# The differential mixer in 32 row steps through all heads

**Profile.** The page is one execution under the profiler, slowest core; times in us unless marked ns, Lnnn a source line. Parts: engine busy times, 40 slices in busy tenths (PEclk is TensorE's granted clock), DMA queues, the critical chain, the costliest instruction groups (busy, mean ns, idle before and its releaser), DMA issues.

```text
span 2479.2 us, 24631 instructions
## 1 busy us (share of the span) xinstructions
PE 2358.9 (95%) x10286; PEld 1866.8 (75%) x10286; DVE 832.0 (34%) x1503; ACT 643.4 (26%) x805; POOL 1141.7 (46%) x430
## 2 busy tenths in 40 slices
PE   8999999999999899999999999999987789999998
PEld 6656888887777678888878788888764447788887
DVE  6566100004465440000164400000597875100003
ACT  2222322222222222222222222122232342322221
POOL 4213554453422455545446455454435663554453
PEclk9999999999999999999999999999998988999999
DMA  5112322221221122222223232222120101322221
GB/s 195 51 57 85 119 93 94 102 83 71 95 75 51 51 102 102 96 91 94 94 99 109 70 117 102 102 90 97 60 102 18 51 34 52 119 86 101 102 73 63
DMA packets 32366, 213.91 MB, mean 86 GB/s; under 512 B 3584, under 2 KB 4736, under 8 KB 9216
## 3 DMA queue, kind: packets, MB, share of 16 engines
q1 hardware_dynamic: 32256, 212.34, 23.9%
HBM read 210.23 MB, written 2.10 MB: 86 GB/s over the span
## 4 chain that ended last, share of the span: by engine, by line
PE 87%; DVE 10%; issue 1%; ACT 0%; POOL 0%; DMA 0%; DVEq 0%; SPq 0%; ACTq 0%
PE bank L805 17%; PE bank L806 16%; PE bank L807 16%; PE bank L849 9%; PE bank L851 9%; PE bank L850 9%; PE bank L836 3%; DVE fY L1701 3%; PE bank L1029 2%; PE bank L1010 1%; PE bank L841 1%; PE bank L912 1%; PE bank L1091 1%; DVE fL L1453 1%; PE bank L1136 1%
## 5 line engine op out<-in xcount | busy, mean ns | idle before, releaser
L636 POOL TENSOR_TENSOR wlo<-raw,whi 128x2048 fp32r<-128x2048 f32 (+4 forms) x184 | 849.4, 4619 | 435.6 <-ACT whi L392 435.6
L805 PE MATMUL bank<-XH,whi 128*128 128x512 f32 x1832 | 727.3, 397 | 17.2 <-DVE fz L1687 10.1
L806 PE MATMUL bank<-XL,whi 128*128 128x512 f32 x1832 | 718.4, 392 | 0.0
L807 PE MATMUL bank<-XH,wlo 128*128 128x512 f32 x1832 | 718.4, 392 | 0.0
L392 ACT CAST whi<-raw 128x2048 fp32r<-128x2048 f32 (+4 forms) x184 | 350.5, 1909 | 412.6 <-PE bank L849 301.9
L805 PEld LDWEIGHTS bank<-XH,whi 128*128 128x128 f32 x1832 | 347.2, 189 | 114.5 <-issue 33.9
L807 PEld LDWEIGHTS bank<-XH,wlo 128*128 128x128 f32 x1832 | 346.9, 189 | 73.8
L806 PEld LDWEIGHTS bank<-XL,whi 128*128 128x128 f32 x1832 | 347.5, 190 | 69.9
L1425 DVE TENSOR_TENSOR hf<-sil,bank 128x512 f32<-128x512 f32 x88 | 60.5, 687 | 899.6 <-PE bank L807 855.1
L650 POOL TENSOR_TENSOR HL<-hf,HH 128x512 fp32r<-128x512 f32 x88 | 114.0, 1295 | 397.1 <-ACT HH L430 397.1
L849 PE MATMUL bank<-whi,HH 128*128 128x512 f32 x704 | 274.4, 390 | 0.0
(11 more groups left out here) (242 smaller groups left out, 2242.8 us busy)
## 6 DMA issues: line engine op xcount, KB each, us to landing
raw<-w_ffn_gu SPq DMA_DIRECT2D x88, 1024.0 KB, 4.7
raw<-w_ffn_dn SPq DMA_DIRECT2D x40, 1024.0 KB, 4.7
raw<-w_diff_in SPq DMA_DIRECT2D x7, 1536.0 KB, 6.3
GB<-gb SPq DMA_DIRECT2D x8, 1024.0 KB, 7.1
raw<-w_ev_in SPq DMA_DIRECT2D x6, 1024.0 KB, 4.8
raw<-w_od_in SPq DMA_DIRECT2D x4, 1536.0 KB, 6.5
raw<-w_mla_pair SPq DMA_DIRECT2D x4, 1280.0 KB, 6.2
raw<-w_mla_o SPq DMA_DIRECT2D x4, 1024.0 KB, 5.9
```

The lines of the kernel that those rows point to most:

```text
L636: pool.tensor_tensor(wlo[:, off:off + size], raw[:, off:off + size], whi[:, off:off + size].bitcast(F32), ALU.subtract).then_inc(lo_ready, 1)
L805: release(pe.matmul(out, whi[:, off:off + P], xh, start=start, stop=False))
L806: pe.matmul(out, whi[:, off:off + P], xl, start=False, stop=False)
L807: return pe.matmul(out, wlo[:, off:off + P], xh, start=False, stop=stop)
```

**Timings so far.**

- median time of 3 runs: 2481.92 us (2481.38 to 2483.25)
- the profiled execution's own time: 2481.4 us
- its span: 2479.2 us
- TensorE busy: 2358.9 us (95%)
- VectorE busy: 832.0 us (34%)
- ScalarE busy: 643.4 us (26%)
- GpSimd busy: 1141.7 us (46%)
- TensorE share of the chain that ended last: 87%
- 512-column fp32r matmul, start to start in the last head (838.03, 838.26): 0.23 us
- VectorE copy of dK from PSUM (start 767.92): 0.69 us
- TensorE busy in 640 to 840 us, by 40 us: 39.83, 38.36, 39.21, 38.38, 37.13 us
- TensorE busy in 840 to 880 us, granted clock: 31.37 us, 0.87

**Computes.**

```python
logits = einsum('bqhmd,bkhmd->bmhqk', q_b, k) * scale - slopes * dist
logits = where(chunk_mask, logits, NEG_BIG)
p = softmax(logits, axis=-1)
a = p[:, 0] - lam * p[:, 1]
o = einsum('bhqk,bkhe->bqhe', a, v)
...
o = rmsnorm(o, g_sub) * (1.0 - lambda_init)
return o.reshape(b, s, DIFF_HEADS * DIFF_V) @ w_o
```

**Modification.** The whole mixer becomes one loop over 32 steps (head, query block). VectorE forms map 0 plus a ratio times map 1 in one pass; ScalarE multiplies the row by the reciprocal of the sum. ScalarE also makes the distance bias and copies the transposed weights from PSUM. The transposes of row s-1 run inside step s, across the border between heads, and so do the value product (step 1 of the next head), the sum of squares (2) and the spread of the root (3). The head's output is split into `YH` and `YL` from a buffer of its own. In the last head the output projection takes its steps in another order, and the last units are walked by `out_pair`.

```diff
--- before.py
+++ after.py
-OUT_DIFF = ((), (0,), (1, 2), (3,), (), (4,), (5,), (6,), (7,))
-DIFF_SLOTS = (STEPS[0:5], STEPS[5:10], STEPS[10:15], STEPS[15:19], STEPS[19:22], STEPS[22:24])
+DIFF_SLOTS = (STEPS[0:4], STEPS[4:6], STEPS[6:10], STEPS[10:12], STEPS[12:16], STEPS[16:18], STEPS[18:24], [])
...
+        YH = sb("YH", [P, KD, S], F32R, ph)
+        YL = sb("YL", [P, KD, S], F32R, ph)
-        dVT = sb("dVT", [P, S], F32, ph)
-        dB = sb("dB", [P, S], F32, ph)
+        dVT = sq[0]
+        dB = [sq[1], shift]
...
+            def exp_row(row, negcol, sumcol):
+
+                rows_.add()
+                act.wait_ge(lg_free, rows_.at())
+                act.activation(row, row, ACT.Exp, bias=negcol, scale=-1.0, accum_out=sumcol).then_inc(exp_done, 1)
+
+            def sums_inverted():
+
+                recx.add()
+                act.wait_ge(rec_ready, recx.at())
+
+            def scale_row(row, col):
+
+                act.activation(row, row, ACT.Copy, scale=col).then_inc(p_ready, 1)
+
+            def keep_p(pt, b, qb):
+
+                n = (qb + 1) * P
+                trx.add()
+                act.wait_ge(tr_done, trx.at())
+                act.copy(pt[:, 0:qb + 1, qb * P:n], bank[b][:, 0:n].rearrange("p (k q) -> p k q", q=P)).then_inc(tr_free, 1)
+
             split_w()
             tiles.add(8)
             auxf.add(2)
...
+            distances(0)
+            for s in range(33):
+                h, j = divmod(s, 4)
+                if s < 32:
+                    n, c = (j + 1) * P, 2 * (s % 2)
                     for m in range(2):
-                        exp_rows(DF, j % 2, m, j, 2 * (j % 2) + m)
-                    if j == 0 and not last:
-                        split_w()
-                    if j > 0:
-                        auxf.add()
-                    if last:
-                        early(((2, 3), (4,), (5,), (6,))[j])
-                        if j in (1, 2):
-                            split_w()
-                auxf.add()
-                if not last:
-                    auxf.add()
-                    tiles.add(3)
-                auxf.add()
-
-            for h in range(8):
-                diff_head(h % 2, h == 0, h == 7)
-            split_x(XH[:, 7, :], DF["Y"][:, 7, :])
+                        exp_row(dL[s % 2][m][:, 0:n], negmax[:, c + m:c + m + 1], rowsum[:, c + m:c + m + 1])
+                    sums_inverted()
+                    scale_row(dL[s % 2][0][:, 0:n], rinv[:, c:c + 1])
+                    if j == 0 or j == 1 and h:
+                        vax.add()
+                if s:
+                    keep_p(dPT, 6, (s - 1) % 4)
+                if j == 2 and h < 7:
+                    distances(h + 1)
+                if j == 3 and h:
+                    high_head(h - 1)
+                if j == 0 and h < 7 or s in (29, 31):
+                    split_w()
+            tiles.add(21)
+            vax.add()
+            high_head(7)
             split_w(2)
             layer_norm((0, 1, 2, 3))
             ffn()
...
-            split_w(3)
-            for h in range(1, 7):
-                inverse_root()
-                split_w()
-            for j in range(7):
-                split_x(XL[:, j, :], DF["Y"][:, j, :], XH[:, j, :])
-                if j == 1:
+            split_w(2)
+            for h in range(9):
+                if h < 8:
+                    split_w()
+                if h:
                     inverse_root()
-                if j in (4, 5):
+                    split_x(YL[:, h - 1, :], dO[(h - 1) % 2][:], YH[:, h - 1, :])
+                if h == 7:
                     split_w()
-            inverse_root()
-            split_x(XL[:, 7, :], DF["Y"][:, 7, :], XH[:, 7, :])
             split_w(2)
             layer_norm()
             ffn()
...
+            def out_k(off, place, xh, xl, ready, begin=False, end=False):
+
+                pe.wait_ge(*ready)
+                for t in range(NB):
+                    if begin:
+                        claim(t)
+                    token_product(t, t, off + place * HALF, xh, xl, begin, end)
+
...
+            def p_transposes(b, src, n):
+
+                probs.add()
+                pe.wait_ge(p_ready, probs.at())
+                claim(b)
+                for i in range(n):
+                    ins = pe.transpose(bank[b][:, i * P:(i + 1) * P], src[:, i * P:(i + 1) * P], ident)
+                ins.then_inc(tr_done, 1)
+                trs.add()
+                freed[b] = (tr_free, trs.n)
+
...
+            def out_pair(sets, source, late):
+
+                def part(t, i):
+
+                    if i == 0:
+                        claim(4 + t)
+                    for j, k in enumerate(sets[i]):
+                        token_product(4 + t, t, offs[i] + j * HALF, *source(k), i == 0 and j == 0, i == 1 and j == len(sets[1]) - 1)
+
+                tb0[0] = 0
+                offs = [begin_unit(0)]
+                for t, then in enumerate(late):
+                    part(t, 0)
+                    then()
+                offs.append(begin_unit())
+                for t in range(NB):
+                    if t >= len(late):
+                        part(t, 0)
+                    part(t, 1)
...
+            for s in range(32):
+                h, j = divmod(s, 4)
+                i, n = h % 2, (j + 1) * P
+                if j == 0:
+                    pe.wait_ge(tile_free, tiles.at())
+                    off = begin_unit()
+                if s == 30:
+                    off = begin_unit()
+                claim(4)
+                claim(5)
+                for m in range(2):
+                    half = slice(64 * m, 64 * m + 64)
+                    logit_end(pe.matmul(bank[4 + m][:, 0:n], dQ[i][half, j * P:n], dK[i][half, 0:n], start=True, stop=True), 4 + m)
+                if j == 0:
+                    v_transposes(7, dVT, tiles.at())
+                if h:
+                    if j == 1:
+                        diff_attend(h - 1)
+                    if j == 2:
+                        squares_of_head()
+                    if j == 3:
+                        spread_of_head()
+                if h < 7:
+                    head_steps(off, DIFF_SLOTS[2 * j])
+                else:
+                    diff_out((0, 2, 4, 5)[j])
+                if s:
+                    p_transposes(6, dL[(s - 1) % 2][0], (s - 1) % 4 + 1)
+                if h < 7:
+                    head_steps(off, DIFF_SLOTS[2 * j + 1])
+                elif j < 2:
+                    diff_out((1, 3)[j])
+            p_transposes(6, dL[1][0], NB)
+            diff_out(6)
+            diff_attend(7)
+
+            def diff_late():
+
+                spread_of_head()
+                diff_out(7)
+
+            out_pair(OUT_KS, headed, (squares_of_head, diff_late))
...
+            def row_logits(out, b, n, bias, scale, negcol):
+
+                dve.wait_ge(lg_done, lgs.at(1))
+                lgs.add()
+                dve.tensor_tensor_reduce(out=out, in0=bank[b][:, 0:n], in1=bias[:, S - n:S], scale=-scale, scalar=BIG,
+                                         op0=ALU.add, op1=ALU.min, accum_out=negcol).then_inc(lg_free, 1)
+
+            def inverse_sums(c):
+
+                exps.add(2)
+                dve.wait_ge(exp_done, exps.at())
+                dve.reciprocal(rinv[:, c:c + 2], rowsum[:, c:c + 2]).then_inc(rec_ready, 1)
+                recs.add()
 
...
-                link(dve.reciprocal(DF["rinv"][:, c:c + 2], DF["rowsum"][:, c:c + 2]))
-                p0, p1 = (DF["L"][j % 2][m][:, 0:n] for m in range(2))
-                link(dve.tensor_scalar(p1, p1, DF["rinv"][:, c + 1:c + 2], lam[:, 7:8], ALU.mult, ALU.mult))
-                dve.scalar_tensor_tensor(p0, p0, DF["rinv"][:, c:c + 1], p1, ALU.mult, ALU.subtract).then_inc(p_ready, 1)
+                link(dve.reciprocal(rinv[:, c:c + 2], rowsum[:, c:c + 2]))
+                link(dve.scalar_tensor_tensor(ratio[:, i:i + 1], rowsum[:, c:c + 1], lam[:, 7:8], rinv[:, c + 1:c + 2], ALU.mult, ALU.mult))
+                dve.scalar_tensor_tensor(dL[i][0][:, 0:n], dL[i][1][:, 0:n], ratio[:, i:i + 1], dL[i][0][:, 0:n],
+                                         ALU.mult, ALU.add).then_inc(rec_ready, 1)
+
+            def head_value(h):
+
+                o = dO[h % 2][:]
+                if h > 1:
+                    dve.wait_ge(act_lo, los.at(h - 1))
+                dve.wait_ge(va_done, vas.at(1))
+                link(dve.tensor_copy(o, bank[7][:]))
+                take_value(lambda: dve.tensor_tensor(sqt[:], o, bank[7][:], ALU.mult))
+
...
-            for h in range(8):
-                diff_head(h % 2, h, h == 0, h == 7)
+            for s in range(32):
+                h, j = divmod(s, 4)
+                n, c = (j + 1) * P, 2 * (s % 2)
+                if j == 0:
+                    dve.wait_ge(db_ready, h + 1)
+                for m in range(2):
```

(173 more changed lines are left out.)

**Forecast.** TensorE was taken to bound the mixer. Savings of 12.1 + 4.4 us against 16.8 us added meant no change, 0.3 us up at most: forecast 2481.5 us, range 2474.5 to 2487.5.

**After the run.** New time over old: 1.010, so slower.

The changed kernel took 2506.65 us (median of 4 runs, 2504.54 to 2507.29) against 2481.65 us for the kernel before on the same chip: a ratio of 1.010, interval 1.0082 to 1.0117. It is 25 us slower.

What follows compares the result with a forecast made beforehand.

Steps and rivals of the forecast that it cites:

- The VectorE and ScalarE work that moves is mostly hidden already: In the mixer, bounded by TensorE: moved VectorE and ScalarE work was claimed mostly hidden, and the sum gave it no term.
- The waits removed: TensorE waits over the heads: 5.8 + 2.7 us go in the last head, 4.4 us of row waits in seven others.
- The border between heads: Start of each head: TensorE waits behind dK's copy with only three transposes as cover, about 0.7 us a head, 4.9.
- Fourteen more switches between projections and transposes: TensorE in the mixer: fourteen more changes between projections and transposes, costing some 1.4 us.
- The second output unit: Last head, step 30: its weights come late through ScalarE's cast and GpSimd, 4.3 us of idle TensorE and 1.8 of clock.
- the wait behind the weights of the last query block: Step 31: the bank copy and head 6's low half both stand behind the weights, costing 2.3 us.
- the split of the fourth output unit: Behind the last head: 12 products fewer cover the split of the fourth unit, costing 1.1 us.
- the norm of the first tokens: Behind the last head: the first token's norm is no longer covered and shows, 1.0 us.
- The rest of the sum: Whole mixer: 12.1 + 4.4 us saved against 16.8 added, so no change, 0.3 us up at most.
- The way to slower: Head borders: slow VectorE passes beside GpSimd delay dK's copy, 1.3 us a head, plus a clock drop: 2488 us; slower 0.19.

**Why the prediction was wrong.**

**The main cause.** The forecast was no change, 2481.5 us; the kernel took 2506.65, against 2481.65 before. In heads 1 to 5 the first pass over SBUF that VectorE makes for the weights of the second query block is held until GpSimd's low-part pass over 3072 weight columns is over (5.64 us for a 128x1 pass). The change puts the copy and the squares of the previous head's value product behind that pass, and TensorE, which takes its products in order, stands 2.55 us at the sum of squares and then runs at the lower clock: 23.7 us in five heads. With nothing but those two VectorE instructions moved ahead of the pass the kernel took 2485.5 us, level with the kernel before (2483.02 beside it); with GpSimd's passes halved and the order left alone (and an output that is no longer the reference's), 2483.6.

**The step that failed: "The VectorE and ScalarE work that moves is mostly hidden already".** The sum had no term for the sum of squares at all: it looked at how much work moved, not at what each moved piece now stands behind. In the kernel before, the copy and the squares followed the value product at once, at the start of a head, with no weight pass ahead of them, and GpSimd's long pass began 10.5 us into the head, behind the root. After the change the squares belong to the second query block, behind its weights, and GpSimd takes the long pass before the root, so that it starts 7.6 us into the head, just ahead of those weights. In place of nothing, this step cost 23.7 us.

**The sign was in the trace before.** The first of VectorE's two weight passes took 2.93 us once where 0.41 is usual for its width, and 1.73 to 1.76 us in each of heads 1 to 5 where 0.48 is usual; each ended 0.15 to 0.22 us behind a GpSimd pass. In these five heads TensorE then waited 0.79 to 0.83 us for the last weight row; in heads 0 and 6, where the pass of the third query block ran free, 0.17. The prediction read slow VectorE passes only as a risk for the border between heads, at 0.6 us a head, and not as VectorE being stopped for as long as GpSimd's instruction lasts.

**The waits removed: right.** It took off waits of 5.8 and 2.7 us in the last head and 4.4 us for weight rows in the other heads; all are gone from the trace.

**The border between heads: the wait right, its size too large, the agreement luck.** It expected each head to wait 0.7 us behind dK's copy, 4.9 in seven heads. The trace has 0.46 in each, 3.2 in all. The page's 4.8 us for this wait holds 1.6 us ahead of the first head as well, which the 4.9 did not count (the kernel before waits 0.54 us there).

**Fourteen more switches between projections and transposes, 1.4 us: not seen.** A head without the wait takes 26.26 us, against 26.6 before.

**The second output unit: the wait right, the clock too small.** Expected were 4.3 us of idle TensorE and 1.8 of clock. The trace has 4.02 us of wait; with the two instructions moved and this unit's cast one step earlier as well, the stretch around it became 7.2 us shorter, so the clock cost 3.2. TensorE's small logits and squares ran slowly too (1.65 and 1.86 us for 0.92 and 1.05), which the nine projection starts of the estimate left out.

**The last query block and the end.** For the wait behind the weights of the last query block it expected 2.3 us; 0.66 + 1.14 were measured. For the split of the fourth output unit it expected 1.1, and 0.53 was measured. For the norm of the first tokens it expected 1.0, but TensorE waits for it twice now, 3.34 and 3.05 us, where it waited 3.06 once, and the stretch from the first of these waits to the feed-forward layer took 20.6 us at a granted clock of 0.85, where it took 18.6 at 1.00 in the kernel with the two instructions moved.

**The rest of the sum came out, by errors that cancel.** With only the two instructions moved, the profiled execution reached the feed-forward layer at 902.07 us against 901.59 before, where the sum had 0.3 us up at most. But in it a border and switches priced 3.1 us too high stand against a clock and a norm priced too low. That agreement is luck.

**The way to slower** that the prediction named, waits of 1.3 us at the borders between heads and 2488 us, did not happen: VectorE was indeed slowed beside GpSimd, but at the squares and not at dK's copy.

**Was the idea of the change at fault?** No. With the two instructions moved and one cast a step earlier the same 32 steps took 2476.82 us, a ratio of 0.9971 (0.9961 to 0.9981) to the kernel before. Putting back only the old two-pass form of the weights left the time at 2509.27 us. Whether the new form of the weights gains anything in the good order wasn't tried, nor was GpSimd's long pass behind the root again.

**What to carry to other kernels.**

When a change moves work into another place of an in-order engine's queue, ask for each piece what stands directly ahead of it there and how long that can take at worst; work that reads PSUM and is ready should go ahead of passes over SBUF that GpSimd can hold. Price such a VectorE pass by the end of the GpSimd instruction beside it, not by its size. And add to a TensorE wait of some microseconds what the clock may take behind it: here waits of 2.55 us cost 4.2 to 5.6.

**What the runs showed of the hardware.**

- A 128x1 scalar_tensor_tensor lasted 5.64 us beside a GpSimd pass of 6.76, and is shown as busy. A 128x2 reciprocal beside the same pass took 0.17, and with the value product moved ahead of the weights its copy and its squares, both reading PSUM, took 0.69 each beside such a pass.
- A tensor_scalar over 128x256 with one SBUF tensor was held as well (5.77 us). The Trainium skill ("SBUF — State Buffer", Who interferes with whom) names the two-port modes of tensor_scalar as a second way to contend; whether it was this mode or the two scalars that it reads from SBUF no run here tells.
- The same 2.55 us wait cost 1.65 us of clock in three heads and about 3 in the other two, where the squares themselves (1.86 us for 1.05) were slow at once.
- Waits of nearly the same length weren't always followed by the lower clock. At the norm a wait of 3.34 us was (granted clock 0.85 in the 20.6 us behind it), and one of 3.16 us ahead of the same instructions, in the kernel with the two instructions moved, was not (1.00 in 18.6 us).
